# Counted products of two constants at 17 waits of TensorE, in a four-block network on one core

**Profiler page.** How to read it: one execution, slowest core, us unless ns; L and a number is a source line. 1 busy time by engine, 2 the same in 40 slices (tenths; PEclk the granted TensorE clock), 3 DMA queues, 4 the chain that set the end, 5 groups by cost and what they waited for, 6 DMA issues and landing times.

```text
span 3562.6 us, 42226 instructions
## 1 busy us (share of the span) xinstructions
PE 3383.0 (95%) x17826; PEld 2768.8 (78%) x17826; DVE 1600.9 (45%) x2730; ACT 1163.6 (33%) x1982; POOL 303.8 (9%) x545
## 2 busy tenths in 40 slices
PE   7999989999999899999999998999999989989999
PEld 5887868887778778886877676888887777767886
DVE  5747534444323454454226544434434325545443
ACT  6446322122433332222235433311112225532222
POOL 1101000000000000001000011300001301012000
PEclk9999999999999899999999898999999899999999
DMA  3111022322226224222214322221021112022420
GB/s 129 48 38 58 20 76 71 118 95 83 74 81 237 86 83 142 71 71 84 68 66 151 128 85 71 71 71 47 26 70 66 40 48 98 1 71 71 142 71 36
DMA packets 190542, 281.97 MB, mean 79 GB/s; under 512 B 18952, under 2 KB 121864, under 8 KB 190224
## 3 DMA queue, kind: packets, MB, share of 16 engines
q1 hardware_dynamic: 188176, 272.19, 22.5%
q10 hardware_dynamic: 2176, 7.08, 0.6%
HBM read 274.01 MB, written 2.10 MB: 77 GB/s over the span
## 4 chain that ended last, share of the span: by engine, by line
PE 89%; ACT 4%; DVE 3%; POOL 2%; issue 1%; DMA 1%; SPq 1%; ACTq 0%; POOLq 0%; DVEq 0%
PE ps L750 10%; PE ps L752 10%; PE ps L751 10%; PE ps L498 6%; PE ps L499 6%; PE ps L500 6%; PE ps L781 5%; PE ps L782 5%; PE ps L783 5%; PE ps L394 4%; PE ps L388 3%; PE ps L1323 3%; PE ps L414 2%; PE ps L566 2%; PE ps L567 2%; PE ps L568 2%
## 5 line engine op out<-in xcount | busy, mean ns | idle before, releaser
L403 ACT ACTIVATE R<-ring 128x1024 fp32r<-128x1024 f32 (+4 forms) x285 | 402.1, 1418 | 1042.1 <-PE ps L752 346.3
L750 PE MATMUL ps<-R,R 128*128 128x512 f32 (+1 forms) x1760 | 654.2, 372 | 16.9 <-DVE R L444 9.8
L751 PE MATMUL ps<-R,R 128*128 128x512 f32 (+1 forms) x1760 | 650.9, 370 | 0.0
L752 PE MATMUL ps<-R,R 128*128 128x512 f32 (+1 forms) x1760 | 650.8, 370 | 0.0
L498 PE MATMUL ps<-R,R 128*128 128x512 f32 (+1 forms) x1016 | 420.0, 413 | 34.5 <-DVE R L444 11.6
L750 PEld LDWEIGHTS ps<-R,R 128*128 128x128 f32 x1760 | 334.5, 190 | 79.7 <-DVE R L444 11.4
L499 PE MATMUL ps<-R,R 128*128 128x512 f32 (+1 forms) x1016 | 388.9, 383 | 0.0
L500 PE MATMUL ps<-R,ringlo 128*128 128x512 f32 (+1 forms) x1016 | 388.0, 382 | 0.0
L752 PEld LDWEIGHTS ps<-R,R 128*128 128x128 f32 x1760 | 334.1, 190 | 56.0
L751 PEld LDWEIGHTS ps<-R,R 128*128 128x128 f32 x1760 | 334.6, 190 | 54.8
L688 DVE TENSOR_TENSOR R<-ring,R 128x2048 fp32r<-128x2048 f32 x88 | 203.6, 2317 | 309.7 <-ACT R L403 309.7
(11 more groups left out here) (273 smaller groups left out, 4698.4 us busy)
## 6 DMA issues: line engine op xcount, KB each, us to landing
ring<-in_w_mod SPq DMA_DIRECT2D x24, 2048.0 KB, 8.0
ring<-in_ffn_w_in SPq DMA_DIRECT2D x44, 1024.0 KB, 11.9
ring<-in_w_ffn_in SPq DMA_DIRECT2D x44, 1024.0 KB, 12.2
ring<-in_ffn_w_out SPq DMA_DIRECT2D x10, 2048.0 KB, 7.9
ring<-in_w_ffn_out SPq DMA_DIRECT2D x10, 2048.0 KB, 7.8
ring<-in_dil_w_in SPq DMA_DIRECT2D x9, 2048.0 KB, 7.7
ring<-in_gdn_w_in SPq DMA_DIRECT2D x8, 2048.0 KB, 8.6
ring<-in_w_o SPq DMA_DIRECT2D x6, 2048.0 KB, 8.4
```

The lines of the kernel that those rows point to most:

```text
L403: return act.e.activation(o, i, fn, **kw)
L750: pe.e.matmul(ps, w[0], x[0], start=(k == 0), stop=False)
L751: pe.e.matmul(ps, w[0], x[1], start=False, stop=False)
L752: t = pe.e.matmul(ps, w[1], x[0], start=False, stop=(k == 7))
```

**Old kernel.**

| | before |
|---|---|
| time, median of 3 runs | 3567.61 us (3564.16 to 3568.55) |
| the profiled execution, span | 3562.6 us |
| mean granted TensorE clock over the span | 0.968 |
| TensorE busy with products (PE) | 3383.0 us, 95% |
| TensorE weight loads (PEld, beside the products) | 2768.8 us, 78% |
| VectorE (DVE) busy | 1600.9 us, 45% |
| ScalarE (ACT) busy | 1163.6 us, 33% |
| share of the chain that ended last | PE 89%, ACT 4%, DVE 3%, POOL 2% |

**Reference program.**

```python
def first_block(x, ...):
    for i in range(DEPTH):                      # DEPTH = 2
        j = i // N_MIXERS
        hn = _rmsnorm(x, norm_mix[i])
        if i % N_MIXERS == 0:
            x = x + _gated_deltanet(hn, gdn_w_in[j], gdn_conv_w[j], ...)
        else:
            x = x + _dilated_attention(hn, dil_w_in[j], ...)
        x = x + _swiglu(_rmsnorm(x, norm_ffn[i]), ffn_w_in[i], ffn_w_out[i])
    return x

def second_block(x, c, ctx, c_ctx, ...):
    for l in range(DEPTH):
        need_ctx_out = l < DEPTH - 1
        ...
        h = modulate(x, sh1, sc1)               # layer norm, scale and shift
        hc = modulate(ctx, sh1x, sc1x)
        y, yc = mixing_sublayer(h, hc, w_in[l], rpb[l], w_s[l], ..., w_o[l], need_ctx_out)
        x = layer_norm(ALPHA * x + g1 * y) * ln1_g[l] + ln1_b[l]
        x = layer_norm(ALPHA * x + g2 * swiglu(modulate(x, sh2, sc2), w_ffn_in[l], w_ffn_out[l])) \
            * ln2_g[l] + ln2_b[l]
        if need_ctx_out:
            ...                                 # the same for ctx
    return x

def reference(x, ...):
    x = first_block(x, ...)
    return second_block(x, c_2, ctx_2, ...)
```

**Change tried.** A helper `pe_keep_busy(name, n)` issues n products of `ones` by `ident` (128 x 128, f32) into the first 128 columns of the named PSUM bank. It is called at 17 places of the execution, each time after the bank is taken and just ahead of a wait of TensorE; the product that follows starts its sum anew in the same bank. The counts are 22 (delta-rule input), twice 12 (first level of the triangular solve, once for each group of heads), 15 (delta-rule output), twice 18 (feed-forward of the first two blocks), 20 (dilated input), 8 or twice 8 (input products of the last two blocks), five times 9 (turned norm rows of the latents) and twice 19 (first transposes of the mixed attention): 224 in all. In `pe_level` the bank is also taken ahead of the wait instead of behind it.

```diff
--- before.py
+++ after.py
@@ -388,6 +388,11 @@
                 x = pe.e.matmul(o, l, r, start=(i == 0), stop=(i == len(pairs) - 1))
             return x
 
+        def pe_keep_busy(name, n):
+
+            for _ in range(n):
+                pe.e.matmul(PS.of(*name)[:, 0:128], ones, ident, start=True, stop=True)
+
         def tp(outs):
             for o, i in outs:
                 k = i.shape[0]
@@ -502,7 +507,7 @@
         def wh_of(p):
             return WH_OF[p.tag].of(p.tag, p.n)
 
-        def pe_products(pieces, wh, lead=1, between={}):
+        def pe_products(pieces, wh, lead=1, between={}, idle={}):
 
 
             for p in pieces:
@@ -527,6 +532,8 @@
                     bank(*product_name(g, g.n, s))
                     if early:
                         PS.keep(*product_name(g, g.n, s))
+                    if early and g is head[0]:
+                        pe_keep_busy(product_name(g, g.n, s), idle.get(s, 0))
                     pe.wait_ge(*at("w lo", g.tag, g.n))
                 for k in range(p.kt):
                     for g in group:
@@ -711,18 +718,18 @@
                 todo.sort(key=lambda x: -x[1])
             return [x for x in todo if c or x not in taken]
 
-        def pe_ffn(tag, ns, then=None, mid={}, between={}, last=None):
+        def pe_ffn(tag, ns, then=None, mid={}, between={}, last=None, idle=0):
             for c in range(12):
                 if c in mid:
                     mid[c]()
                 if c < 11:
-                    pe_ffn_in(tag, ns, c, between)
+                    pe_ffn_in(tag, ns, c, between, 0 if c else idle)
                 if c == 11 and "last" in between:
                     between["last"]()
                 if c:
                     pe_ffn_out(tag, ns, c - 1, then, last)
 
-        def pe_ffn_in(tag, ns, c, between):
+        def pe_ffn_in(tag, ns, c, between, idle):
 
 
 
@@ -739,6 +746,8 @@
                     bank("ffn", tag, c, j, s, p)
                     if len(group) > 1:
                         PS.keep("ffn", tag, c, j, s, p)
+                    if i == 0 and (j, s, p) == group[0]:
+                        pe_keep_busy(("ffn", tag, c, j, s, p), idle)
                     pe.wait_ge(*at("wi lo", tag, c, p))
                 for k in range(8):
                     for j, s, p in group:
@@ -911,7 +920,7 @@
             pool.mark("end", tag, "pool")
 
         def pe_ffn1(tag, then=None, mid={}, last=None):
-            pe_ffn(tag, [S], then, mid, {}, last)
+            pe_ffn(tag, [S], then, mid, {}, last, 18)
 
         def dve_ffn1(tag, before, l, then=None, early=None, mid={}, last=None):
             dve.wait_ge(*at("end", before, "pe"))
@@ -1173,6 +1182,8 @@
 
             n, J = NS2[s], N.J
             ps = bank("rows", N.tag, s)
+            if s == 0:
+                pe_keep_busy(("rows", N.tag, s), 9)
             pe.wait_ge(*at("row parts", N.tag, s))
             tp([(ps[0:3 * J, b * 128:(b + 1) * 128], RWF[s][:, b, 0:3 * J]) for b in range(n // 128)]).then_inc(
                 *pe.done("rows turned", N.tag, s))
@@ -1330,6 +1341,8 @@
                         for c in range(0, nb, 4):
                             k = min(4, nb - c)
                             ps = bank(tag, m, e, "turn", c)
+                            if m == 0 and e == 0:
+                                pe_keep_busy((tag, m, e, "turn", c), 19)
                             pe.wait_ge(*at("exp", tag, m, e))
                             tp([(ps[:, i * 128:(i + 1) * 128], attn_l(m, e)[:, (c + i) * 128:(c + i + 1) * 128])
                                 for i in range(k)]).then_inc(*pe.done("turned", tag, m, e, c))
@@ -1880,7 +1893,7 @@
                 *dve.done("x lo", "o gdn", k))
 
         def pe_gdn(hg):
-            pe_products(qkv_pieces(hg), WHG[hg], 2 - hg)
+            pe_products(qkv_pieces(hg), WHG[hg], 2 - hg, {}, {} if hg else {0: 22})
             for c in range(4):
                 ps = bank("k turned", hg, c)
                 pe.wait_ge(*at("k beta", hg, 3))
@@ -1973,8 +1986,10 @@
             t.then_inc(*pe.done("mask", hg, n, h))
 
         def pe_level(hg, n, h):
+            ps = bank("level tt", hg, n, h)
+            if n == 0 and h == 0:
+                pe_keep_busy(("level tt", hg, n, h), 12)
             pe.wait_ge(*at("masked", hg, n, h))
-            ps = bank("level tt", hg, n, h)
             if n == 0:
                 tp([(hs4(ps, c), sl4(Xb, h, c)) for c in range(4)]).then_inc(*pe.done("level tt", hg, n, h))
                 return
@@ -2101,7 +2116,7 @@
             fill_columns("gdn out w", a["gdn_w_out"], 8)
 
         def pe_gdn_out():
-            pe_products(gdn_out_pieces(), WHGO, 2)
+            pe_products(gdn_out_pieces(), WHGO, 2, {}, {0: 15})
             pe.mark("end", "gdn out", "pe")
 
         def pool_gdn_out():
@@ -2353,7 +2368,7 @@
             t.then_inc(*pe.done("dil o", f))
 
         def pe_dil():
-            pe_products(dil_pieces(), WHD, 2)
+            pe_products(dil_pieces(), WHD, 2, {}, {0: 20})
             pe.mark("end", "dil in", "pe")
 
             pe.wait_ge(*at("end", "dil in", "act"))
@@ -2766,7 +2781,7 @@
                     PS.release("spread", N.tag, 0)
                     if l:
                         pe_residual(N, 0)
-            pe_products(in_pieces(l), WHM[l], 3, {1: context, 0: latents})
+            pe_products(in_pieces(l), WHM[l], 3, {1: context, 0: latents}, {1: 8 * l, 0: 8})
             pe.mark("end", ("in", l), "pe")
 
         def act_in_weights(l, i):
```

**Estimate beforehand.** TensorE's own chain was taken to set the end, with products behind its waits slowed by the lower clock. Of 43 us recoverable, 65% is 28 us, less 4 us of filler delay: 24 us net, 3543 us, range 3524 to 3561 us.

**Effect.** Faster: a run takes 1.1% less time than it did.

The kernel with the fillers took 3528.70 us (median of 4 runs, 3525.45 to 3537.5) beside 3568.08 us of the kernel before (4 runs, 3564.16 to 3570.33): a ratio of 0.9894, 95% interval 0.9879 to 0.9908, 39 us less. Measured again, beside the kernel before on one chip, the ratio was 0.9925 (0.9902 to 0.9947): 3534.97 us (6 runs) beside 3562.80 us (17 runs). Both say faster.

What follows compares the result with a forecast made beforehand.

Steps and rivals of the forecast that it cites:

- The strongest way to a slower kernel that was named: At the 17 waits: clock still falls, fillers run at half clock, each wait ends about 0.5 us later; 3576 us; slower: 0.05.
- A filler takes about 0.19 us and fits into the wait.: At 15 touched waits: 8 to 22 fillers take 1.5 to 4.2 us, shorter than the idle 2.4 to 6.1 us.
- Two places have no idle time, and nine fillers there cost about 1.8 us each.: Ahead of the turned norm rows of the two input products: TensorE doesn't idle; fillers delay work 4 us in all.
- 43 us of lost clock could come back at the touched waits, and 65% of it will.: Slices with touched waits: short of full clock by 55 us, about 12 while TensorE idled; 65% of 43 is 28 us.
- the 4 us of cost: Turned norm rows of the two input products: fillers delay work by about 1.8 us each, taken off the 28 us.
- Behind some waits VectorE or ScalarE is the limit.: Behind some touched waits, unnamed: one reason that part of the 43 us won't come back; no size of its own.

**Why the prediction was right, and why the first measurement went beyond its 24 us.**

Forecast were 3543 us, 24 us less, with a range of 3524 to 3561 us; measured were 3528.70 us beside 3568.08 us, 39 us less.

The main cause of the gain: small products issued while TensorE waits keep its granted clock up, so that the real products behind the wait run at 2.4 GHz from the start instead of 1.2 GHz. At the delta-rule output product TensorE idled 4.27 us and the second product behind it took 0.63 us; with 15 fillers it idled 0.92 us and that product took 0.39 us. The wait itself ended no earlier, and the stage was 1.56 us shorter. Over the 17 touched waits the first pair of traces gives 24.2 us, against the 24 us forecast; with a second trace of each kernel the four pairs give 24 to 31 us, and the whole change measured beside the kernel before gave 27 us in a repeat (ratio 0.9925, 0.9902 to 0.9947). The mechanism and the size were right; that one pair agrees to a fraction of a microsecond is luck.

The Trainium skill, "TensorE: Matmul & The Clock Gate", section "HAM oscillation — how this bites in real kernels", describes the same thing for waits on DMA: bursts of matmuls with waits between them fall back to the lower clock and start each burst slow. This case's trace agrees, with waits on VectorE: products started every 0.43 us at the lower clock and every 0.23 us at the full one.

That the counts matter was shown by halving them all: the time was that of the kernel before within the noise (ratio 0.9991, 0.9976 to 1.0007), and at the output product, with 2.68 us still idle, the products again took 0.63 us. With the full counts 0.2 to 1.5 us stayed idle, and the clock fell at one of 27 such waits in two traces; without fillers, after 2.5 to 6.1 us, it fell at all 28 in two traces (in a third, of the kernel with the attention's fillers alone, it stayed up behind one wait of 3.04 us).

The strongest way to a slower kernel that was named was that the clock falls in spite of the fillers, and they run at half clock and end each wait about 0.5 us later. With half the fillers the clock did fall, and the kernel was no slower. In the changed kernel itself the rest came true at one wait, the norm rows at the end: the clock was already down, nine fillers took 4.19 us, and the transposes behind them started 1.1 us later.

Step by step:

- *A filler takes about 0.19 us and fits into the wait.* Somewhat small: 22 fillers took 5.08 us, 0.23 us each, and 0.47 us each where the clock was already down. They still end ahead of the data at the product waits (0.92 us idle left at the output product).
- *Two places have no idle time, and nine fillers there cost about 1.8 us each.* Right: 2.0 us each. With those two calls taken out, together with the solve's, the two stages took 14.33 and 20.03 us instead of 16.33 and 22.03 us.
- *43 us of lost clock could come back at the touched waits, and 65% of it will.* The net sum was right (24.2 us, after the 4 us of cost). The first pair of traces has 61 us' worth of full clock back over the whole span, 16 of them in the first attention stage, told of below, so some 45 us elsewhere, near the 43 us forecast; the share of 65% was a guess, and it fits. The gain was not spread evenly. In the first pair of traces eight waits (mixer inputs and outputs, the first two feed-forward heads, one input product, both heads of the attention) gave 1.4 to 2.5 us each, the rows ahead of the third block's feed-forward 4.05 us, the fourth block's input product 6.14 us net. The last two are not shown to be all the fillers': with the attention's fillers alone these two places, without any filler, were 4.06 and 3.52 us shorter as well.
- *Behind some waits VectorE or ScalarE is the limit.* Right for the triangular solve: its 24 fillers gave back 5.1 us of full clock (short stretches of 6.8 and 3.4 us at half clock are gone) and 0.15 us of time, because TensorE then stood still for VectorE, 0.2 to 0.8 us at each of the next steps. The rows ahead of the fourth block's feed-forward gave nothing either in the first trace (1.1 us longer), but for another reason: behind the next stop there, 2.66 us that no filler covers, the clock was down for 6.8 us instead of 3.4 us. In the second trace of the changed kernel this place was 1.1 us shorter.
- *What was not in the forecast: 14.5 us in a stretch that the change doesn't touch.* The first measurement showed 39 us. In the first attention stage the trace of the kernel before had about 27 us at the lower clock, with no idle time of TensorE in it, and that of the changed kernel had none; between the same two waits the stage took 150.66 us and 136.14 us. A second trace of the same changed kernel had the stretch again, at 150.61 us, and a span of 3538.1 us instead of 3523.5 us. So these 14.5 us come and go between executions of one kernel and aren't the change's. With the attention's fillers alone, which stand at the head of that stage, the stretch was there as well, so they don't prevent it.

What stays open: what sets off that stretch, and whether the whole change makes it rarer. There is no trace of the kernel before without it; of two traces of the changed kernel one had it, of two of the kernel before both. Times of the kernel before ran from 3549.5 to 3574.3 us, which would fit executions with and without it, but times alone don't show which.

**What to carry to other kernels.**

A wait of TensorE costs its idle time and then the products behind it at half clock; where the wait can't be shortened, dummy products into the bank that comes next bought back 1.4 to 2.5 us a wait at eight waits here in one trace, and at seven of the eight in another, as long as they left 0.2 to 1.5 us idle and not 2.2 us or more. Leave them out where TensorE isn't idle (nine of them cost 2.0 us) and where another engine paces the steps behind the wait (24 of them gave 0.15 us). Where the clock is already down when they start, they take twice as long (nine of them 4.19 us instead of 2.17 us), and fewer fit into the wait. When a gain is larger than the touched places hold, look for the rest where nothing was changed, and trace the same kernel twice before it is booked to the change.

**What the runs showed of the hardware that was not expected.**

TensorE's clock fell where the trace shows no idle time. In the attention stage, whose products are small (64 x 512, 128 x 64, 128 x 128, in chains of at most 16 instructions), the trace of the kernel before shows it at full clock, busy without a gap, and then at the lower clock:

```profile
1994.13 1.00 PE L1453 MATMUL ps<-KC,U 128*128 128x2 f32 x8
1995.06 1.55 PE L1323 MATMUL ps<-U 64*128 64x512 f32 x4
...
2000.98 2.93 PE L1323 MATMUL ps<-U 64*128 64x512 f32 x4
```

Four instructions of the same shape take 1.55 us and, 6 us later, 2.93 us; in the first trace of the changed kernel they take 1.55 us from 1933 us on, through the rest of the stage.

The Trainium skill, "TensorE: Matmul & The Clock Gate", section "What's actually happening", says that the watch on TensorE's activity runs freely, isn't reset when a kernel starts, and so makes the same kernel vary from run to run. The two traces of the changed kernel, 14.6 us apart with the difference in one stage, are of that kind; that this is the cause no run here shows.

Lost clock and lost time are not the same. From before to after, in the first pair of traces, the granted clock summed over the span rose by 61 us' worth of full clock (shortfall 3562.6 x 0.032 = 114 us before, 3523.5 x 0.015 = 53 us after), and the span fell by 39.1 us.
